# Gather buffers left unfilled, and the norm row's matmuls set before the rank matmuls

### Which function is being tuned?

```python
def _rmsnorm(x, g):
    xf = x.astype(jnp.float32)
    y = xf * lax.rsqrt(jnp.mean(xf * xf, axis=-1, keepdims=True) + EPS)
    return (y * g.astype(jnp.float32)).astype(x.dtype)

def _moe(h, w_rg, b_rg, w_re, b_re, w_eg, w_eu, w_ed):
    ...
    g_star = jnp.argmax(p_group, axis=-1)
    ...
    top_v, top_i = lax.top_k(e_sel, TOP_K_IN_GROUP)
    w_top = jax.nn.softmax(top_v, axis=-1) * p_sel
    ...
    for g in range(N_GROUPS):
        sl = slice(g * EXPERTS_PER_GROUP, (g + 1) * EXPERTS_PER_GROUP)
        a = jnp.einsum('nd,edf->nef', hf, w_eg[sl])
        u = jnp.einsum('nd,edf->nef', hf, w_eu[sl])
        act = jax.nn.silu(a) * u * combine[:, sl, None]
        out = out + jnp.einsum('nef,efd->nd', act, w_ed[sl])
    return out.reshape(lead + (D_MODEL,))

y_prompt = _rmsnorm(yp, norm_final)
y_sample = _rmsnorm(ys, norm_final)
```

### What was edited?

The two fills of the gather buffers with zeros are removed, and the counts of the semaphore `columns` go down by two. On TensorE the two matmuls of the norm row move from behind the slot tables to a place among the clock-keeping multiplications ahead of the rank matmuls: 13 multiplications become 6, the norm row, 4; the 5 behind the slot tables become 6. The row of ones is filled earlier on VectorE, with a semaphore of its own, and ScalarE's two copies of the norm row stand ahead of its exponentials.

```diff
@@ GpSimd
             pool.wait_ge(h2_stored[1], 48)
-            for u in range(2):
-                pool.memset(XG[u][:], 0.0).then_inc(columns, 1)
-            pool.wait_ge(columns, 2)
             pool.wait_ge(h2_stored[0], 32)
             pool.wait_ge(rows_ready, 1)
@@ move_rows
-                pool.wait_ge(columns, 2 * n + 4)
+                pool.wait_ge(columns, 2 * n + 2)
@@ TensorE
-            keep_clock(13)
+            keep_clock(6)
+            pe.wait_ge(ones_made, 1)
+            pe.wait_ge(nfin_in, 16)
+            for c in range(2):
+                ins = mm(P[2 + c][:], ONEROW[:], NFIN[0:1, 512 * c:512 * c + 512], start=True, stop=True)
+            ins.then_inc(nfin_mm, 1)
+            keep_clock(4)
             pe.wait_ge(sel_ready, 1)
...
             pe.wait_ge(lg_out, NB)
-            pe.wait_ge(nfin_in, 16)
-            for c in range(2):
-                ins = mm(P[2 + c][:], ONEROW[:], NFIN[0:1, 512 * c:512 * c + 512], start=True, stop=True)
-            ins.then_inc(nfin_mm, 1)
-            keep_clock(5)
+            keep_clock(6)
             pe.wait_ge(gathered[0], 16)
             turn_rows(0)
@@ ScalarE
             run_units(range(NU))
+            act.wait_ge(nfin_mm, 1)
+            A(NFIN[:, 0:512], P[2][:], ACT.Copy)
+            A(NFIN[:, 512:D], P[3][:], ACT.Copy).then_inc(nfin_out, 1)
             act.wait_ge(exp_in, 2)
             A(RG[2][:], RG[2][:], ACT.Exp).then_inc(exp_out, 1)
             act.wait_ge(exp_in, 3)
             A(R1["e2"][:], R1["d"][:], ACT.Exp).then_inc(exp_out, 1)
             A(DUMMY[:], EPSC[:], ACT.Silu)
-            act.wait_ge(nfin_mm, 1)
-            A(NFIN[:, 0:512], P[2][:], ACT.Copy)
-            A(NFIN[:, 512:D], P[3][:], ACT.Copy).then_inc(nfin_out, 1)
@@ VectorE
+            V.memset(ONEROW[:], 1.0).then_inc(ones_made, 1)
             dve.wait_ge(lg_out, NB)
...
-            V.memset(ONEROW[:], 1.0)
             link(V.memset(IF1[:], float(NOTOK)))
```

More of the change, by code:

```diff
@@ L481, in decoder_step @@
         pool_passed = sem("pool_passed")
-        nfin_in, nfin_mm, nfin_out = sem("nfin_in"), sem("nfin_mm"), sem("nfin_out")
+        nfin_in, ones_made, nfin_mm, nfin_out = (sem(n) for n in ("nfin_in", "ones_made", "nfin_mm", "nfin_out"))
         out_rows, x3_ready = sem("out_rows"), sem("x3_ready")
```

### What does the profiler show before the change?

How to read it: one execution, slowest core, us unless ns; L and a number is a source line. 1 busy time by engine, 2 the same in 40 slices (tenths; PEclk the granted TensorE clock), 3 DMA queues, 4 the chain that set the end, 5 groups by cost and what they waited for, 6 DMA issues and landing times.

```text
span 796.7 us, 12378 instructions
## 1 busy us (share of the span) xinstructions
PE 715.7 (90%) x5118; PEld 534.2 (67%) x5118; DVE 340.8 (43%) x630; ACT 246.0 (31%) x496; POOL 82.2 (10%) x135
## 2 busy tenths in 40 slices
PE   4999999999999999999999999989999977777730
PEld 3888997778999999778999977864444422222210
DVE  6653359654565336435344532751323211111128
ACT  6233474544454342334222232411111100100013
POOL 2404000000000100000000010221113121111100
PEclk9999999999999999999999999989999999999985
DMA  8732111113132722613223289889999999999945
GB/s 314 230 107 62 54 53 53 54 53 106 54 98 62 264 82 99 220 53 97 62 80 110 78 297 398 302 284 374 419 415 418 418 418 417 419 419 419 412 163 219
DMA packets 82503, 172.49 MB, mean 216 GB/s; under 512 B 8064, under 2 KB 42208, under 8 KB 82432
## 3 DMA queue, kind: packets, MB, share of 16 engines
q1 hardware_dynamic: 72736, 148.51, 50.2%
q0 software_dynamic: 9712, 23.20, 7.9%
HBM read 162.73 MB, written 18.74 MB: 228 GB/s over the span
## 4 chain that ended last, share of the span: by engine, by line
PE 69%; SPq 14%; DVE 8%; DMA 4%; ACT 3%; issue 2%; POOLq 0%; ACTq 0%; DVEq 0%
PE bank L756 44%; SPq L566 10%; PE bank L1219 7%; PE bank L1235 4%; SPq L572 3%; DMA expert_down<-in_w_exp_down 2%; DVE w_split L1593 2%; PE bank L1151 1%; ACT w_split L1273 1%; PE bank L776 1%; PE bank L1186 1%; PE bank L1041 1%; PE bank L1047 1%; DMA x_rows<-in_x_prompt 1%; DVE token_out L2185 1%
## 5 line engine op out<-in xcount | busy, mean ns | idle before, releaser
L756 PE MATMUL bank<-hT_split,w_split 128*128 128x272 f32 x1152 | 154.1, 292 | 0.0
L756 PEld LDWEIGHTS bank<-hT_split,w_split 128*128 128x128 f32 x1152 | 147.4, 188 | 2.1 <-issue 0.9
L1219 PE MATMUL bank<-expert_gate_up,gatheredT 128*64 128x512 f32 x512 | 115.0, 595 | 21.3 <-DMA expert_gate_up<-in_w_exp_up 20.4
L756 PE MATMUL bank<-w_split,hT_split 128*128 128x512 f32 (+1 forms) x576 | 130.9, 381 | 0.4 <-DVE w_split L1593 0.4
L756 PEld LDWEIGHTS bank<-w_split,hT_split 128*128 128x128 f32 x576 | 100.6, 189 | 23.1 <-issue 3.3
L1593 DVE TENSOR_TENSOR w_split<-w_raw,w_split 128x2048 fp32r<-128x2048 f32 (+1 forms) x35 | 75.9, 2168 | 83.7 <-ACT w_split L1273 83.7
L1219 PEld LDWEIGHTS bank<-expert_gate_up,gatheredT 128*64 128x64 f32 x512 | 39.4, 137 | 93.7 <-issue 62.8
L1273 ACT ACTIVATE w_split<-w_raw 128x2048 fp32r<-128x2048 f32 (+1 forms) x35 | 63.4, 1812 | 42.4 <-PE bank L756 17.5
L1235 PE MATMUL bank<-expert_down,expert_actT 128*64 128x512 f32 x256 | 58.5, 597 | 13.2 <-DMA expert_down<-in_w_exp_down 8.1
L2156 DVE TENSOR_TENSOR expert_act<-expert_silu,bank 128x256 f32<-128x256 f32 x16 | 6.7, 421 | 119.5 <-ACT expert_silu L1547 119.5
L756 PE MATMUL bank<-gla_outT_split,w_split 128*128 128x272 f32 x384 | 49.4, 288 | 0.0
(11 more groups left out here) (372 smaller groups left out, 837.0 us busy)
## 6 DMA issues: line engine op xcount, KB each, us to landing
expert_gate_up<-in_w_exp_gate SPq DMA_DIRECT2D x64, 512.0 KB, 14.4
expert_gate_up<-in_w_exp_up SPq DMA_DIRECT2D x64, 512.0 KB, 15.3
expert_down<-in_w_exp_down SPq DMA_DIRECT2D x32, 1024.0 KB, 17.2
w_raw<-in_w_in SPq DMA_DIRECT2D x15, 1024.0 KB, 5.5
w_raw<-in_w_in SPq DMA_DIRECT2D x16, 512.0 KB, 4.7
s_state<-in_state_gla POOLq DMA_DIRECT2D x4, 1024.0 KB, 9.5
out_sample_gla_state<-s_state POOLq DMA_DIRECT2D x4, 1024.0 KB, 6.1
w_raw<-in_w_proj_gla SPq DMA_DIRECT2D x8, 512.0 KB, 4.4
```

The costliest lines, as they stand in the source:

```text
L756: ins = mm(out, stat(x, k), mov(y, k), start=first and n == 0 and m == 0, stop=last and n == len(ks) - 1 and m == 2)
L1219: ins = mm(P[2 + u][64 * half:64 * half + 64, :].rearrange("p (m n) -> p m n", m=2), XT[0][:, k, 64 * half:64 * half + 64], WGU[gb][:, k / ...
```

### How long did it take before?

| | before |
|---|---|
| time, median of 3 | 798.0 us |
| profiled execution, own time | 798.78 us |
| its span | 796.7 us |
| TensorE (PE) busy | 715.7 us (90%) |
| VectorE (DVE) busy | 340.8 us (43%) |
| ScalarE (ACT) busy | 246.0 us (31%) |
| GpSimd (POOL) busy | 82.2 us (10%) |
| DMA, mean over the span | 216 GB/s |
| granted clock of TensorE, mean | 0.979 |

### What did the forecast say?

The prediction took expert-weight transfers to bound the kernel from 560 to 740 us; ranks 10 us late, less 1 to 1.5 us, left about 8.5 us of extra dry DMA: 798.0 + 8.5 = 806.5 us, range 803 to 811.

### Faster or slower?

New time over old: 1.0126, so slower.

| | before | after |
|---|---|---|
| time, median (4 runs each) | 798.31 us | 808.18 us (806.72 to 809.09) |
| profiled execution, own time | 798.78 us | 808.96 us |
| its span | 796.7 us | 806.9 us |
| TensorE (PE) busy | 715.7 us (90%) | 717.4 us (89%) |
| DMA, mean over the span | 216 GB/s | 214 GB/s |

The kernel became slower by 1.26%: the ratio of after to before is 1.0126, 95% interval 1.0106 to 1.0146. That is about 10 us.

What follows compares the result with a forecast made beforehand.

Steps and rivals of the forecast that it cites:

- The fills give nothing: On GpSimd, taking away the two gather-buffer fills (1.87 us from 516.96 us) gains nothing; the row numbers set the first gather.
- When the row lands: The norm row's load, issued at 516.46 us, lands 9.4 us later, at 525.9 us; TensorE wants it near 518.5 us.
- The strongest way to the other side: Norm row lands within 3 us, TensorE does not stop, ranks move only 0.5 us: 797.2 us; chance of faster 0.03.
- Program order: On TensorE the rank matmuls, ready at 521.64 us, wait behind norm row and four multiplications: at full clock 7.9 us late.
- The clock: Half clock after a 7 us gap: norm matmuls 3.6 us, four multiplications about 3.3 us, ranks up to 11 us late.
- The step that was mis-sized: From 10 us delay at the ranks to about 8.5 us of extra dry DMA, after taking off 1 to 1.5 us.
- the discount: 1 to 1.5 us off: gathers meet an emptier DMA, and norm matmuls no longer stand ahead of the first turn.
- From the delay to the end: What the first pair loses before the weight stream is full shows at the end almost one for one.
- The term left open: A slow clock in the first gate and up matmuls could add 2 to 3 us, outside the sum.

### Why was the prediction right: the wait, the clock and the dry DMA?

**The main cause.** The kernel went from 798.31 to 808.18 us. The moved matmuls need the norm row, and its load ends about 7 us after TensorE asks for it. TensorE stood still for 6.79 us and held up the rank matmuls behind them, which did not need the row: they started at 532.53 instead of 521.64 us. With the row loaded earlier, and the matmuls left where the change put them, the kernel took 797.73 us against 797.67 us for the kernel before on the same chip (ratio 0.9997, 0.9984 to 1.0010). So neither the place of the matmuls, nor the new order on ScalarE, nor the earlier row of ones costs anything above 0.8 us, the upper end of that interval; the whole loss of about 10 us hangs on the wait for that load. This is shown.

**The fills give nothing.** The prediction put their worth at zero, since GpSimd waits for the row numbers long after them. It was right, as far as the spread of the times lets one see: with the fills alone taken out of the kernel before, it took 798.77 us against 797.67 us, ratio 1.0005 (0.9988 to 1.0021).

**When the row lands.** The prediction read 9.4 us from issue to landing in the trace of before and took it over. After the change it was 8.9 us, the row there at 525.0 us (525.9 us had been foretold; the whole stage begins about 0.3 us earlier in this trace). The strongest way to the other side, a landing within 3 us, did not come about. The row is only 4 KB, but it is issued behind a 512 KB store on the same queue and beside about 5 MB of expert weights, and the DMA share is 0.94 to 1.04 from 520 to 526 us. The store took 9.2 us and landed at 524.8 us, 0.2 us ahead of the row. Where the row was loaded earlier, at 495.96 us, behind four loads of 16 KB instead of the store and at a DMA share of 1.03 to 1.05, it took 5.4 us. So it was slow there without the store too; that the store adds the rest fits these figures, but was not tried by itself. The Trainium skill ("DMA: Bandwidth & Descriptors", section on the anatomy of one DMA on the gpsimd path) gives about 2 us of fixed cost and very little for 4 KB. This trace does not agree for a DMA that shares busy engines: 8.9 us. By the page's figure the row would have landed at about 518.1 us, an estimate, and TensorE would not have waited.

**Program order.** The prediction had the ranks wait behind the norm matmuls although their own input was ready. The trace shows it: VectorE had written the selection at 521.05 us, TensorE stood idle until 525.14 us and ran the norm matmuls first. The Trainium skill ("PSUM — Partial Sum Buffer", section "Engine vs sequencer instructions") says the same: matmuls start and complete in program order. The trace agrees.

**The clock.** The prediction expected a fall to half clock in the gap, 3.6 us for the norm matmuls and 3.3 us for the four clock-keeping multiplications behind them, and so ranks "up to 11 us late", and took 10 us. The granted clock was 0.87 at 522 to 524 us and 0.50 from 524 us on (1.2 instead of 2.4 GHz), the norm matmuls took 3.75 us, the four multiplications 3.78 us, and the ranks were 10.9 us late. That the 11 us came out so closely is partly luck: the row landed 0.9 us earlier than foretold, and the multiplications took about 0.5 us longer. With TensorE kept busy through the wait, the norm matmuls took 1.95 us, the ranks started 1.8 us earlier, 0.92 MB more were moved by 560 us (2.2 us of the full stream), and the span was 2.1 us shorter. So, by the profiled executions, about 2 us of the 10 are the clock that the gap itself took away; the timed medians, 805.64 against 808.18 us, point the same way, with intervals that overlap. The other part of the slow clock is not the gap's: the four multiplications still took 3.68 us with only 0.65 us of idle time ahead. In the kernel before the clock also fell, to 0.50 at 528 to 530 us. The norm matmuls do not bring it down by themselves: with the row loaded earlier they ran at 517.96 us and the granted clock stayed at 1.00 until 528 us. What makes it fall stays open.

**The step that was mis-sized.** From 10 us of delay at the ranks the prediction took off 1 to 1.5 us and came to 8.5 us; measured were about 10 us. Two terms add up to that. The ranks were 10.9 us late instead of 10. And the discount was too large, for a wrong reason: it counted that the norm matmuls no longer stand ahead of the first turn (the transposes of the first gathered rows). They do not, and the first turn was indeed only 7.5 us late (542.25 against 534.74 us). But the weight stream is not restarted by the first turn. It is restarted by the load of pair 2's down weights (the third pair of experts), which waits until the second of the two gathers has landed, and that was 10.35 us late (544.38 against 534.03 us). Only the faster landing of the gathers in the empty DMA counts: the first took 3.8 instead of 6.1 us, the second 4.3 instead of 5.1 us. With the row loaded earlier the first turn came 3.1 us sooner than in the kernel before, that load went out 0.15 us later, and the time did not change: that load, and not the first turn, sets it. The range, 803 to 811 us, held the 808.18 us.

**From the delay to the end.** The prediction said that time lost before the stream is full comes through almost one for one. In the changed kernel 3.96 MB less had been moved from 516 to 560 us; at the stream's 418 GB/s these are 9.5 us, and the span grew by 10.2 us. With pair 2's down weights let go without waiting for the gathers, 0.48 MB more were moved by 560 us (1.1 us of stream), and the span was 1.6 us shorter, although the first pair's matmuls started 0.55 us later. The gain is smaller than the 2.3 us foretold, and by the timed runs it is not clear of the measurement (806.82 against 808.18 us, with overlapping intervals of the two ratios); that the stream's missing bytes and not TensorE's late start set the end rests on the bytes by 560 us of five kernels against the kernel before, which all agree with the spans within 0.8 us.

**The term left open.** The prediction said that a slow clock in the first gate and up matmuls could add 2 to 3 us, outside its sum. In the changed kernel it did not come: they took 7.09 us, as before. It can come all the same: in the one profiled execution with only the fills taken away they took 9.27 us at a granted clock of 0.50 until 540 us, the next gate and up weights went out 1.4 us later than in the kernel before, the DMA fell to 244 and 176 GB/s from 540 to 544 us, 0.66 MB less had been moved by 560 us (1.6 us of stream), and the span was 2.0 us longer. So here the load that restarted the stream, 0.3 us earlier than in the kernel before, did not set the time alone: the next one has to follow before its bytes have run out.

### What carries over to other kernels?

Work moved into another engine's waiting time must have its inputs there by then; look up when the input lands in the trace (issue plus landing time under the present load), not how small the transfer is. If it lands later, everything behind the moved work in the engine's program order inherits the difference, however ready it is. And when a later stage is a full stream of transfers, price a delay by the event that lets the stream restart, and by the bytes not moved until the stream is full.

### What did the runs show of the hardware that was not expected?

- A clock kept busy did not stay up. With 20 instead of 6 multiplications ahead of the norm matmuls TensorE had only 0.65 us of idle time between 515.74 and 530 us, and yet the granted clock fell to 0.80 at 526 to 528 us and 0.50 at 528 to 530 us.
- Two gathers with the same work landed in 3.8 and 4.3 us where no other transfer ran (0 GB/s from 532 to 540 us), and in 6.1 and 5.1 us while weights were still arriving (DMA share 0.85 to 1.01 from 526 to 532 us).
- A 4 KB load among weight loads at a DMA share near 1 took 5.4 us behind four loads of 16 KB (one trace), and 8.1 to 9.5 us with a 512 KB store ahead of it on its queue (five traces).
